# Gated attention's values and gates: one panel and 512-column products in place of two panels and 256-column products

## The diff under test

1. The two panels of a head become two row panels `gla_vg`, as the output projections have them: the first holds channels 0 to 511, the second 512 to 1023, each with 256 value columns and 256 gate columns side by side. SP loads each with two DMAs of 512 KB.
2. A step is now 128 tokens by 512 columns: values and gates of a token tile in one bank. A head has 32 steps. They run two token tiles at a time (`pair`), piece by piece: tiles 0 and 1 use piece 0, then piece 1, 2, 3; then tiles 2 and 3. In the second pass a piece is given free after its last step (`pieces_used`).
3. `value_gate_rows` copies a bank with one 128x512 Copy into `GVG`, where value and gate of a tile lie side by side; `gates` then applies Silu to a head's 4x256 gates in place, in one instruction.
4. The orders of ACT and DVE: pieces 0, 1 and 2 of head `hd + 2` are split at tile 3 of head `hd`, and piece 3 at tile 0 of the next head, ahead of `head_operand`.

```diff
-        add("gla_v", "odd_w_in", 0, [D + GV * hd], TM)
-        add("gla_g", "odd_w_in", 0, [2 * D + GV * hd], TM)
+        add("gla_vg", "odd_w_in", 0, [D + GV * hd], RMA)
+        add("gla_vg", "odd_w_in", 512, [D + GV * hd], RMB)
...
             def value_gate_products(hd, upto):
                 while hd < GH and at["gate"] < upto:
-                    i, step_ = at["gate"] // 16, at["gate"] % 16
-                    t, k = step_ // KC, step_ % KC
...
+                    i = at["gate"] % 16
+                    j, pair = i // 4, at["gate"] // 16
+                    t, k = 2 * pair + i // 2 % 2, 2 * j + i % 2
+                    piece_ = 2 * (FIRST_PANEL["gla_vg"] + 2 * hd) + j
+                    tok, cols = slice(t * P, (t + 1) * P), slice(512 * (k % 2), 512 * (k % 2) + 512)
+                    if pair == 0 and i % 4 == 0:
+                        w_ready(piece_ + 1)
+                    if k == 0:
+                        value_rows[t] = next_chunk()
+                    ins = product3(value_rows[t][:, :], x_hi[:, k, tok], x_lo[:, k, tok], piece(w_hi, piece_)[:, cols],
+                                   piece(w_lo, piece_)[:, cols], k == 0, k == KC - 1)
+                    if k == KC - 1:
                         ins.then_inc(chunk_done, 1)
+                    elif t == TT - 1 and k % 2:
+                        ins.then_inc(pieces_used, 1)
...
-                        value_gate_products(hd + 1, 16 * t + 10)
+                        value_gate_products(hd + 1, KC * t + 5)
...
-                        value_gate_products(hd + 1, 16 * t + 16)
+                        value_gate_products(hd + 1, KC * t + KC)
...
+            def value_gate_rows(hd, t):
+                c = stage_chunk("gla_vg") + TT * hd + t
+                bank = wait_chunk(act, c)
...
+                free_chunk(act.activation(GVG[:, hd % 2, t, :], bank[:, :], ACT.Copy), c)
+            def gates(hd):
+                chunk_read(act, stage_chunk("gla_vg") + TT * hd + TT - 1)
+                g = GG[:, hd % 2, :, :]
+                act.activation(g, g, ACT.Silu).then_inc(S["gla_gates"], 1)
```

## The program it belongs to

```python
def odd_mixer(x, w_in, w_gate2, b_gate, head_norm_g, w_out):
    proj = x @ w_in                                  # 1024 -> 3088 columns
    q, k, v, g_out, g_low = jnp.split(proj, [512, 1024, 2048, 3072], axis=-1)
    log_g = jax.nn.log_sigmoid((g_low @ w_gate2 + b_gate)) / 16.0
    o = gla_chunked(q, k, v, log_g)                  # 4 heads, 128 key and 256 value channels, chunks of 64 tokens
    o = rms_norm(o, head_norm_g).reshape(bsz, seqlen, 1024) * jax.nn.silu(g_out)
    return o @ w_out

def gla_chunked(q, k, v, log_g):
    b_cs = jnp.cumsum(log_g, axis=2)                 # within a chunk
    q_t, k_t, k_end = q * exp(b_cs) * DK ** -0.5, k * exp(-b_cs), k * exp(b_cs[:, :, -1:] - b_cs)
    att = tril(q_t @ k_t.T)
    o = att @ v + q_t @ S_before                     # S = diag(decay) S + k_end.T @ v, chunk by chunk
```

## Baseline

| | |
|---|---|
| time, median of 3 runs | 2241.73 us (2240.78 to 2241.8) |
| the profiled execution's own time | 2241.84 us |
| its span, first to last instruction | 2239.8 us |
| granted TensorE clock, mean | 0.997 of full speed |
| busy: PE, DVE, ACT, POOL | 2199.1, 1364.6, 1028.4, 133.3 us |
| matrix products | 10989 |
| gated attention, first value product to last head's transposes | about 969 to 1121 us of the span |

### Its profile

One profiled execution on the slowest core, in us unless ns is written; L12 is line 12 of the kernel. 1 busy time (PEld: TensorE's weight loads), 2 busy tenths in 40 slices (PEclk: granted clock), 3 DMA queues, 4 the chain that ended last, 5 costly groups with the idle time before them and its releaser, 6 DMA issues.

```text
span 2239.8 us, 27711 instructions
## 1 busy us (share of the span) xinstructions
PE 2199.1 (98%) x10989; PEld 1809.0 (81%) x10989; DVE 1364.6 (61%) x2020; ACT 1028.4 (46%) x1810; POOL 133.3 (6%) x142
## 2 busy tenths in 40 slices
PE   8999999999999999999999999999999999999998
PEld 6886888877888888888887778888877787788777
DVE  5999877644756465735574485656553834641664
ACT  3253765342545543345434354553254534533453
POOL 1020000130000000400013000000000000000000
PEclk9999999999999999999999999999999999999999
DMA  6352235413576552321151436653233132123113
GB/s 176 104 156 82 76 99 185 167 57 132 180 209 155 163 169 94 124 76 57 57 192 62 151 95 209 177 143 113 95 132 95 38 94 76 57 95 94 57 40 121
DMA packets 188357, 260.51 MB, mean 116 GB/s; under 512 B 18083, under 2 KB 140710, under 8 KB 184006
## 3 DMA queue, kind: packets, MB, share of 16 engines
q1 hardware_dynamic: 172854, 198.52, 27.8%
q0 software_dynamic: 5712, 37.90, 7.2%
q10 hardware_dynamic: 9664, 22.33, 2.8%
HBM read 222.17 MB, written 9.18 MB: 103 GB/s over the span
## 4 chain that ended last, share of the span: by engine, by line
PE 88%; DVE 6%; ACT 4%; issue 1%; DMA 1%; ACTq 0%; DVEq 0%
PE gemm L842 25%; PE gemm L844 25%; PE gemm L843 25%; PE aux L973 3%; PE aux L1230 1%; PE aux L1252 1%; DVE w_lo L2643 1%; PE aux L843 1%; PE aux L842 1%; PE aux L844 1%; PE aux L1659 1%; ACT w_hi L1729 1%; PE gemm L1149 1%; DVE x_lo L2666 1%; DVE work L2781 1%
## 5 line engine op out<-in xcount | busy, mean ns | idle before, releaser
L842 PE MATMUL gemm<-x_hi,w_hi 128*128 128x512 f32 x1296 | 517.8, 400 | 4.6 <-DVE x_lo L2666 4.6
L844 PE MATMUL gemm<-x_hi,w_lo 128*128 128x512 f32 x1296 | 505.6, 390 | 0.0
L843 PE MATMUL gemm<-x_lo,w_hi 128*128 128x512 f32 x1296 | 505.6, 390 | 0.0
L2643 DVE TENSOR_TENSOR w_lo<-raw,w_hi 128x1024 fp32r<-128x1024 f32 x222 | 277.9, 1271 | 279.1 <-ACT w_hi L1729 278.0
L1729 ACT ACTIVATE w_hi<-raw 128x1024 fp32r<-128x1024 f32 x222 | 229.2, 1054 | 219.5 <-PE gemm L844 172.5
L842 PEld LDWEIGHTS gemm<-x_hi,w_hi 128*128 128x128 f32 x1296 | 243.9, 188 | 73.6 <-issue 18.2
L2639 DVE TENSOR_TENSOR w_lo<-raw,w_hi 128x1024 fp32r<-128x1024 f32 x140 | 169.2, 1222 | 207.4 <-ACT w_hi L1727 198.3
L844 PEld LDWEIGHTS gemm<-x_hi,w_lo 128*128 128x128 f32 x1296 | 243.7, 188 | 51.9
L843 PEld LDWEIGHTS gemm<-x_lo,w_hi 128*128 128x128 f32 x1296 | 244.1, 188 | 48.0 <-issue 1.0
L842 PE MATMUL gemm<-w_hi,y_hi 128*128 128x512 f32 (+1 forms) x640 | 246.9, 386 | 1.3 <-DVE h L2730 1.3
L843 PE MATMUL gemm<-w_lo,y_hi 128*128 128x512 f32 (+1 forms) x640 | 242.3, 379 | 0.0
(11 more groups left out here) (398 smaller groups left out, 3215.5 us busy)
## 6 DMA issues: line engine op xcount, KB each, us to landing
raw<-in_mlp_w_dram SPq DMA_DIRECT2D x52, 1024.0 KB, 5.8
raw<-in_w_in_dram SPq DMA_DIRECT2D x31, 1024.0 KB, 5.2
work<-in_mlp_w_dram SPq DMA_DIRECT2D x18, 1024.0 KB, 11.4
work<-work POOLq DMA_DIRECT2D x12, 1024.0 KB, 7.2
raw<-in_odd_w_in_dram SPq DMA_DIRECT2D x12, 1024.0 KB, 5.3
raw<-in_even_w_in_dram SPq DMA_DIRECT2D x10, 1024.0 KB, 5.3
raw<-in_even_w_in_dram SPq DMA_DIRECT2D x16, 512.0 KB, 5.3
raw<-in_xa_w_k_dram SPq DMA_DIRECT2D x8, 1024.0 KB, 5.5
```

The source lines that it names most:

```text
L842: pe.matmul(dst, a_hi, b_hi, start=first, stop=False)
L843: pe.matmul(dst, a_hi, b_lo, start=False, stop=False)
L844: return pe.matmul(dst, a_lo, b_hi, start=False, stop=last)
L2643: dve.tensor_tensor(w_lo[:, s % W_SLOTS, :, :], raw_panel(s // 2)[:, :, half], w_hi[:, s % W_SLOTS, :, :].bitcast(F32), ALU.subtract)\
```

## Measured

The kernel needs nearly the same time, 0.2% more.

The changed kernel takes **2245.74 us** (median of 11 runs, 2243.76 to 2249.12) against 2241.32 us of the kernel before (11 runs, 2239.64 to 2245.18): ratio 1.002, 95% interval [1.0012, 1.0027], so +4.4 us, as much as 0.2%. The forecast was 2244.4 us. The profiled execution of the change took 2243.76 us (span 2241.8), the shortest of the 11; three longer ones are read with the last experiments.

A forecast was written before the change was run, and what follows sets the result against it. PE's stream of products without holes bounds the gated attention. Products (-1.2, -0.8, -1.1) and passages (+2.2, +3.6) give +2.6 with roundings kept; on 2241.84 us that forecasts 2244.4 us, range 2238.0 to 2248.0.

The forecast's parts named there:

- The worth of a product: Gated attention: one 512-column product (227.0 ns) replaces two of 256 (119.9 each), saving 12.9 ns a pair, 4.95 us over 384.
- The third rival: 512-column products do not give 227 ns with moving weights: +6.6 us, 2248.4; chance 0.04.
- The entry cost: Heads 0 to 2: each piece of products strewn between small ones pays about 0.05 us extra (0 to 0.1).
- The chain on ACT and DVE: Between heads: splits delay tile 3's copy, then Silu, fourth split and `y_lo`; second `gkv` 15.8 us after `tile_output(hd, 2)` starts.
- The first rival: ACT and DVE waits stay hidden and the product gain arrives: 2236.9 to 2238.1 us; chance 0.12.
- The passage to the second `gkv` in the last head: From `tile_output(2, 2)` to tile 1's second `gkv`: 15.8 us in place of 12.2, +3.6.
- Passages 0 to 1 and 1 to 2: From `tile_output(hd, 2)` to the next head's second `gkv` of tile 1: 15.8 us against 14.7, +1.1 each.
- The likeliest case: The whole timetable sum, no clock loss counted: 2244.4 us, own bounds 2241.7 to 2246; chance 0.68.
- The second rival: Granted clock falls after PE's long wait in the last head, costing 1.7 to 3.4 us: 2246.1 to 2247.8; chance 0.16.
- the clock's term in the sum: Last head, behind PE's 3.2 us wait: the sum carried no clock loss.
- the 1.1 us stops at tile 0: Heads 1 and 2: PE waits 1.1 us at the second `gkv` for DVE's late copy of tile 3.

The follow-up runs named there:

- the last experiments: The changed kernel, unaltered, executed three times more (2248.1, 2247.91, 2249.25 us), and once more with its last-head wait filled by 15 useless products (2243.7 us).
- e4: The changed kernel with three weight splits ahead of tile 2's copy and square, and the Silu with its table loads behind the operand: 2236.93 us.
- e6: The changed kernel with three splits ahead of tile 2's copy and square and the operand ahead of the fourth split, the earlier kernel's order: 2237.64 us.
- a2: The changed kernel, unaltered, executed once more to see where its clock falls: 2248.1 us.
- a4: The changed kernel, unaltered, executed once more as a third draw: 2249.25 us.
- e5: The changed kernel with 15 useless 512-column products filling PE's wait for `y_lo` in the last head: median 2245.91 us; one further execution 2243.7 us.
- a3: The changed kernel, unaltered, executed once more as a second draw: 2247.91 us.
- e2: The changed kernel with the splits of pieces 0 to 2 put ahead of tile 2's copy and square on ACT and DVE: 2238.72 us.
- e1: The changed kernel with the finished head's operand made ahead of the fourth piece's split on ACT and DVE: 2242.53 us.
- e3: The changed kernel with the Silu and its two table loads moved behind the operand's high part on ACT: 2240.47 us.

## Review

### Why the prediction was right, and where it was not

The time lies 1.3 us above the forecast, inside the range, at the edge of the 4.5 us that the prediction took for no difference (the interval, [1.0012, 1.0027], lies above 1). The steps in turn:

- **The worth of a product: right.** In the first head, which has 96 of the 384 products, the 2nd and the 96th stand at 967.26 and 988.59 us, 94 distances: 226.9 ns (forecast 227.0), and the run is 1.23 us shorter (forecast 1.2). The Trainium skill's distance (TensorE: Matmul & The Clock Gate, section "Wait — 56ns, not 53.3ns?") would have made it 0.24 us by estimate, 96 x 2.5 ns; the measurement decides for the rows. The third rival falls with it.
- **The entry cost: right.** Head 0 to its T0 -0.84 (forecast -0.8), from the passage to the next T0 -0.59 (forecast -0.56).
- **The chain on ACT and DVE: right.** Copy of tile 3 at T0 + 7.52 (7.6), the fourth split at 12.7 (12.8), the second `gkv` at 15.76 (15.8), the stop at tile 0 1.0 (1.1), the wait at the transposes 1.2 (1.3), the one for `y_lo` 2.8 recorded (3.2). The first rival, waits hidden, falls. The passage to the second `gkv` in the last head cost +3.54 (+3.6).
- **Passages 0 to 1 and 1 to 2: the size was off.** +1.34 in place of +1.1. What was left out is that the two halves of `gkv` overlap. One half alone takes 0.62 us until the next product, without any stop (e4, 1013.48 to 1014.10), and both halves together take no more (e4, 1095.63 to 1096.26: 0.63). A second half that had to wait has its 0.63 us to itself (e6, 1097.62 to 1098.25), so a stop between the halves costs 0.3 us beyond the delay of the second.
- **"The likeliest case", with the clock at 1.00 in the last head: wrong.** The second rival, at 0.16, came true in all four traces of the change. From the second `gkv` to the last transposes it took 22.24 us in place of 19.36 (+2.9, within the rival's 1.7 to 3.4), in a2 to a4 20.95, 21.01 and 22.35 (+1.6, +1.65, +3.0). The two were no alternatives: the fall comes on top of the timetable, 2.6 + 1.6 to 3.0 us. The step that failed is the clock's term in the sum, put at nothing behind a wait of 3.2 us on the strength of "after the 0.65 us there now the stretch keeps 1.00", a wait a fifth as long; it measured 2.88 us in the stage of the first trace. The Trainium skill (same page, section "What's actually happening") has the lower level as the default, which activity lifts. The traces agree: 0.57 of full speed behind the wait (1105 to 1110 us), 1.00 with the wait filled (e5); the prediction used the section only to call the fall possible.
- **And a fall that no step held:** the 1.1 us stops at tile 0 were counted as lost in the timetable of the passage; in four of eight traces they also lowered the clock, +1.3 us.

That the number came so near is partly luck. In the first trace the stage holds 2.99 us of timetable (2.6, and 0.4 for the lost overlap) and 2.88 of clock; in a2, a3 and a4 it grew by 5.83, 5.97 and 7.28 us. The median grew by 4.4, less than the stage in any of these traces. Three executions were 2247.9 to 2249.25 us, the first profiled one 2243.76, with the same instructions and waits. The mean granted clock of every execution is on record to 0.001, and a step of 0.001 goes with about 1.3 us (the change takes 2243.76 at 0.998 and 2248.9 at 0.994). At the same clock, 0.997, four executions of the change average 2245.13 us and 30 of the kernel before 2241.27, +3.9; at 0.996 it is +3.4 (3 against 6 executions), at 0.998 +3.5 (1 against 19). So most of the median's +4.4 stands at equal mean clock, nearer to the timetable's 3.0 than to the stage's growth. Why the falls in the stage do not show in full in the median is left open; filling the long wait (e5) removed one fall in both of its traces, with the second `gkv` 0.8 us later, and did not show in the median either.

### What to carry to other kernels

Wider products are worth what the distances of starts say, but a change that cuts PE's work must be followed through every in-order queue that frees its banks: here splits a few instructions out of place cost more than the 384 wider products gained. With the old order back the gain is there (e6: 2237.64 us), and with the Silu moved behind the operand too PE never waits in the stage (e4: 2236.93 us, 0.9982 of the kernel before). Ask of each moved instruction who is queued behind it, and count in the passage where PE has least work. A stop of PE can cost more than its length: 0.3 us where it comes between two products that overlap, and 1.3 to 3 us where the granted clock falls behind it.

### What was unexpected of the hardware

Falls of the granted clock came in mid-program behind short stops: one recorded wait of 2.06 us (e2), two of 1.19 and 1.37 (e1), and in some executions one of 0.65 (1.0 between starts). One of 1.19 (e3), and single ones of 0.62 (e6) and 0.65 (before), left it at 1.00 in the traces at hand. The loss in the sums above came as about 1.7 or 3.4 us, not in between. Which of several equal stops lowers the clock is not fixed by the program: it changes between executions of one kernel, and with it the time.
